# Decode attention: a unit's new-token scores, with mask and pick, issued ahead of its past scores

### Which function is being tuned?

```python
def fox_attend(q, k, v, cq, ck, q_pos, k_pos):
    s = jnp.einsum("bqhd,bkhd->bhqk", q, k) * (HEAD_DIM ** -0.5)
    bias = jnp.swapaxes(cq, 1, 2)[:, :, :, None] - jnp.swapaxes(ck, 1, 2)[:, :, None, :]
    mask = k_pos[None, :] <= q_pos[:, None]
    p = jax.nn.softmax(jnp.where(mask, s + bias, -jnp.inf), axis=-1)
    return jnp.einsum("bhqk,bkhd->bqhd", p, v)

def sb_attend(q, k, v, q_pos, k_pos):
    z = jnp.einsum("bqhd,bkhd->bhqk", q, k) * (HEAD_DIM ** -0.5)
    mask = k_pos[None, :] < q_pos[:, None]
    log_1m = jnp.where(mask, jax.nn.log_sigmoid(-z), 0.0)
    suffix = lax.cumsum(log_1m, axis=3, reverse=True) - log_1m
    a = jnp.where(mask, jnp.exp(jax.nn.log_sigmoid(z) + suffix), 0.0)
    return jnp.einsum("bhqk,bkhd->bqhd", a, v)
...
    ka_all = jnp.concatenate([ck_a, ka], axis=1)      # 2048 past keys, 16 new ones
    c_all = jnp.cumsum(jnp.concatenate([cf_a, logf], axis=1), axis=1)
    oa = fox_attend(qa, ka_all, va_all, c_all[:, p:], c_all, q_pos, k_pos)
    ob = sb_attend(qb, kb_all, vb_all, q_pos, k_pos)
```

### What was edited?

The mask matmul, the new tokens' pick (FoX alone) and the new tokens' score matmuls, which stood behind the past scores, go ahead of them, with a count of their own on `dsc_ready`. The past scores' row groups are taken in an order that ends with the group whose rows the new scores use. In a FoX unit VectorE waits for the new scores first and takes their maximum, then waits for the past scores.

```diff
             def scores(n):                     # VectorE
                 if n < DB:
-                    plain_wait(dve, dsc_ready, NC1 * (n + 1))
+                    plain_wait(dve, dsc_ready, NC1 * n + 1)
                     if n:
                         dve.wait_ge(dneg_ready, n)
+                    dve.tensor_reduce(d_max[:, 1:2], bank[:, DNEW, 0:DS], AX.X, ALU.max).then_inc(dmax_step, 1)
+                    plain_wait(dve, dsc_ready, NC1 * (n + 1))
                     dve.tensor_reduce(d_max[:, 0:1], bank[:, DSC:DSC + CH, :].rearrange("p r s -> p (r s)"), AX.X, ALU.max
                                       ).then_inc(dmax_step, 1)
-                    dve.tensor_reduce(d_max[:, 1:2], bank[:, DNEW, 0:DS], AX.X, ALU.max).then_inc(dmax_step, 1)
                     dve.wait_ge(dmax_step, 2 * n + 2)
...
             # TensorE, scores(n), behind the past's pick matmuls
+                out = bank[:, DNEW, 0:DS]
+                pe.matmul(out, tselb[:], mask[g][0:DS, 0:DS], start=True, stop=False, skip_group_check=True)
+                if g == 0:
+                    pe.matmul(out, pick_cur[:], c_hl[:, PAST:KEYS], start=False, stop=False, skip_group_check=True)
                 pe.wait_ge(qc_done, n + 1)
+                for hh in range(2):
+                    for half in range(2):
+                        for j in range(NPAIR):
+                            h = 2 * j + hh
+                            mm = pe.matmul(out[32 * j:32 * j + 32], q_t[own, half, h, :],
+                                           knT[own, g].rearrange("p (k s) -> p k s", s=32)[:, 2 * h + half, new],
+                                           start=False, stop=(hh == 1 and half == 1), skip_group_check=True)
+                mm.then_inc(dsc_ready, 1)
                 pe.wait_ge(kx_done, CH * (n + 1))
                 for hh in range(2):
                     for half in range(2):
-                        for r in range(4):
+                        for r in ((b // 2 + k) % 4 for k in (1, 2, 3, 4)):
                             rows_r = slice(32 * r, 32 * r + 32)
...
                             if hh == 1 and half == 1:
                                 mm.then_inc(dsc_ready, 1)
-                out = bank[:, DNEW, 0:DS]
-                pe.matmul(out, tselb[:], mask[g][0:DS, 0:DS], start=True, stop=False, skip_group_check=True)
-                if g == 0:
-                    pe.matmul(out, pick_cur[:], c_hl[:, PAST:KEYS], start=False, stop=False, skip_group_check=True)
-                for hh in range(2):
-                    for half in range(2):
-                        for j in range(NPAIR):
...
-                mm.then_inc(dsc_ready, 1)
```

### What does the profiler show before the change?

How to read it: one execution, slowest core, us unless ns; L and a number is a source line. 1 busy time by engine, 2 the same in 40 slices (tenths; PEclk the granted TensorE clock), 3 DMA queues, 4 the chain that set the end, 5 groups by cost and what they waited for, 6 DMA issues and landing times.

```text
span 1045.3 us, 27328 instructions
## 1 busy us (share of the span) xinstructions
PE 998.6 (96%) x11204; PEld 855.5 (82%) x11204; DVE 664.2 (64%) x982; ACT 463.9 (44%) x912; POOL 282.9 (27%) x293
## 2 busy tenths in 40 slices
PE   5899999999999999999999998999988999998997
PEld 5898779887778888988889987888776888887786
DVE  5658365644676446756556722787778877887387
ACT  5522313221122222332322322776788877887353
POOL 2300000000000001111011110441286666665497
PEclk9999999999999999999999999999999999999999
DMA  6366698688989888788889787866544242521443
GB/s 232 112 242 229 204 339 305 263 340 325 338 327 324 315 303 297 294 325 339 308 316 334 275 278 222 234 156 144 129 102 100 72 101 62 110 61 51 141 162 142
DMA packets 121473, 234.02 MB, mean 224 GB/s; under 512 B 60552, under 2 KB 91272, under 8 KB 103952
## 3 DMA queue, kind: packets, MB, share of 16 engines
q1 hardware_dynamic: 96016, 209.33, 59.2%
q10 hardware_dynamic: 25344, 23.08, 6.5%
HBM read 204.52 MB, written 27.86 MB: 222 GB/s over the span
## 4 chain that ended last, share of the span: by engine, by line
PE 77%; DVE 7%; POOL 5%; issue 5%; ACT 4%; DMA 1%; ACTq 1%; DVEq 0%; POOLq 0%; SPq 0%
PE bank L888 29%; PE bank L875 8%; PE bank L952 7%; PE bank L997 6%; PE bank L1739 5%; PE bank L1246 5%; PE bank L1222 4%; PE bank L1199 4%; PE bank L980 3%; DVE pr L1483 2%; PE bank L1261 1%; PE bank L1177 1%; DVE om L1494 1%; POOL o_nat L1914 1%; POOL m_stat L1901 1%
## 5 line engine op out<-in xcount | busy, mean ns | idle before, releaser
L888 PE MATMUL bank<-w_hi,hT_hi 128*128 128x256 f32 (+1 forms) x896 | 260.3, 291 | 3.7 <-DVE hT_lo L620 3.3
L888 PE MATMUL bank<-w_lo,hT_hi 128*128 128x256 f32 (+1 forms) x896 | 253.1, 283 | 0.3 <-issue 0.3
L888 PE MATMUL bank<-w_hi,hT_lo 128*128 128x256 f32 (+1 forms) x896 | 253.0, 282 | 0.2 <-issue 0.2
L888 PEld LDWEIGHTS bank<-w_hi,hT_hi 128*128 128x128 f32 x896 | 170.7, 190 | 10.1 <-DVE hT_lo L620 5.3
L888 PEld LDWEIGHTS bank<-w_hi,hT_lo 128*128 128x128 f32 x896 | 170.6, 190 | 0.8 <-issue 0.8
L888 PEld LDWEIGHTS bank<-w_lo,hT_hi 128*128 128x128 f32 x896 | 170.9, 191 | 0.1
L534 ACT ACTIVATE u_out<-bank 128x256 f32<-128x256 f32 x112 | 43.0, 384 | 272.2 <-PE bank L888 271.8
L730 DVE STREAM_TRANSPOSE k_buf<-k_buf 128x2048 f32<-128x2048 f32 x64 | 145.5, 2294 | 5.1 <-DMA k_buf<-in_cache_sb_k 4.7
L1604 POOL TENSOR_TENSOR pr<-pr,om 128x1023 f32<-128x1023 f32 (+3 forms) x64 | 94.6, 1485 | 66.7 <-DVE om L1494 50.5
L1222 PE MATMUL bank<-ident,pr 128*128 128x128 f32 x576 | 86.1, 277 | 5.3 <-POOL pr L1604 2.8
L1246 PE MATMUL bank<-pT,v_nat 128*64 128x128 f32 x1152 | 85.6, 280 | 0.7 <-ACT oT L1398 0.7
(11 more groups left out here) (217 smaller groups left out, 1950.1 us busy)
## 6 DMA issues: line engine op xcount, KB each, us to landing
k_buf<-in_cache_fox_k SPq DMA_DIRECT2D x32, 1024.0 KB, 9.8
v_ring<-in_cache_fox_v SPq DMA_DIRECT2D x32, 1024.0 KB, 7.9
k_buf<-in_cache_sb_k SPq DMA_DIRECT2D x32, 1024.0 KB, 8.5
v_ring<-in_cache_sb_v SPq DMA_DIRECT2D x32, 1024.0 KB, 7.8
w_raw<-in_w_in SPq DMA_DIRECT2D x14, 1024.0 KB, 9.7
out<-u_out ACTq DMA_DIRECT2D x72, 128.0 KB, 5.2
q_scratch<-u_out ACTq DMA_DIRECT2D x64, 128.0 KB, 5.5
k_nat<-out SPq DMA_DIRECT2D x32, 256.0 KB, 4.2
```

Of the source, the lines that this page charges most:

```text
L888: mm = pe.matmul(bank[:, U + i % 2, w_cols(c)], a[:, k, hcols(s)], b[c % 2][:, k, w_cols(c)], start=(k == 0 and n == 0), stop=(k == KD - 1 ...
```

### How fast was the old version?

| | us |
|---|---|
| median of three runs | 1048.91 |
| profiled execution, its own time | 1047.04 |
| span of the profile | 1045.3 |
| PE busy | 998.6 (96%) |
| PEld busy (weight loads, beside PE) | 855.5 (82%) |
| DVE busy | 664.2 (64%) |
| ACT busy | 463.9 (44%) |
| POOL busy | 282.9 (27%) |
| L952, past scores, 2048 matmuls | 72.3 |
| L965, new scores, 512 matmuls (100 to 640 us) | 7.4 |
| L737, VectorE maximum of the past, 8 | 18.3 |

### What was expected?

The prediction took TensorE's instruction stream, 96% busy, to bound the kernel where the change acts. From 1048.9 us it took 1.6 us for seams and 0.4 us for VectorE's chain, giving 1047.0 us, range 1044.3 to 1050.0 us.

### Did it help?

Run time stayed within half a per cent, up by 0.26%.

The changed kernel took 1050.94 us (median of 22 runs, 1047.89 to 1056.17), the kernel before 1048.89 us beside it: ratio 1.0026, 95% interval 1.0015 to 1.0036. The ratio goes by the fast runs alone, which leaves out one run of the kernel before (1927.34 us), and it is not the quotient of the two medians, which differ by 2.05 us. That is a small but real loss, about 2.7 us by the ratio. The forecast was 1047.0 us in a range up to 1050.0 us, so it named the wrong side.

A forecast was written before the change was run, and what follows sets the result against it.

The forecast's parts named there:

- nothing is removed: On TensorE, the mask and new scores only move within a full stream, costing about the same 0.48 us ahead of the past scores.
- a spared change between the two kinds of matmul: On TensorE, one seam between tiles and whole-array work is saved: about 0.1 us a unit, 1.6 us over 16 units.
- the wait for the long past matmuls to drain only moves: On TensorE, the 0.84 us of idle weight loading is not saved; it moves in front of the projection's next piece.
- VectorE's shorter chain: In eight units the 0.17 us maximum leaves VectorE's chain, about 0.2 us each; at most 1.0 us returned, 0.4 counted.
- TensorE's stream to set the pace: Where the change acts, TensorE is 96% busy and its instruction stream sets the pace; new scores fill no idle hole.
- the two gains: 1.6 us from spared seams on TensorE and 0.4 us from VectorE's chain, taken off 1048.9 us.
- strongest way to slower: The next piece's weight load exposes the drain: 0.2 us a unit, about 1052 us; slower by over 0.3% had chance 0.12.
- too small to tell from none: Whole kernel: about 1047 us; chances 0.64 within 0.3%, 0.24 faster and 0.12 slower by over 0.3%.

### Why was the prediction wrong?

**The main cause.** The change lost 0.26% (1.0015 to 1.0036) because TensorE ran out of instructions in the middle of the score stages, the stretches in which it makes the scores of one of the 16 units. Instructions reach TensorE in packets of 16,384 bytes, and its stops lie whole blocks of 256 instructions apart. A projection piece issues a matmul every 0.12 us, a score stage 160 of them in under 5 us, each with a weight load. So a score stage uses a packet up in about 4 us, and where a packet border falls late in a stage the next packet can come too late. In unit 10 of the changed kernel TensorE had issued all that it had 4.2 us into the stage, the packet landed at 6.05 us, and the next matmul ran at 7.48 us. Over the 16 units these stops were 3.1 us before and 8.7 us after. In the profiled execution the longest of them was followed by 3.4 us at the lower clock (0.50 granted), in which another 1.5 us were lost.

Three runs isolate it. The changed order with 82 tiny matmuls put into TensorE's idle time at the head, which only move the packet borders, took 0.9961 of the kernel before (0.9948 to 0.9974); the old stops went, and new ones came where the borders now lay. The changed order without the reloads of V, which held the instruction packets up, had 0.8 us of stops left and took 0.9915 (0.9896 to 0.9933). With VectorE's part of the change undone and TensorE's kept, the kernel took 1.0013 (0.9997 to 1.0030), but the stops stayed (7.9 us), so they are not VectorE's doing.

**Why the new order is hit harder at the same borders.** The borders lie at almost the same place of a unit's instructions in both programs, but the new order gets there sooner, because the 32 short new-token matmuls are issued in the first 0.4 us instead of the last. Without the reloads of V, where little stops it, the matmul at the border in units 9, 10, 13 and 15 started 3.76, 4.72, 2.63 and 4.51 us into the stage in the old order and 3.12, 4.21, 2.04 and 3.66 us in the new one: 0.5 to 0.85 us sooner. Unit 15 shows it cleanly: the packet landed 2.66 us into the stage before and 2.70 us after the change. TensorE went on 1.3 to 1.5 us after a landing wherever it stopped inside a unit, so here at about 4.0 us, and that was in time for the old order (4.51) and some 0.3 us late for the new one (3.66), whose stage took 0.31 us more than undisturbed. In units 9, 10 and 13 the packet itself also landed 0.9 to 1.6 us later into the stage than before. In unit 10 that was 6.05 us in one profile of the new order and 4.80 us in another that differed in VectorE's part alone, against 4.49 us before; how much of this lateness the order causes, and how much differs from execution to execution, stays open.

The Trainium skill, "Runtime: NRT & Kernel Launch", section "Instruction fetch mechanics", states that instructions are refilled in 16 KiB blocks of 256 while the current block runs, and that the cost of crossing a border is mostly hidden. The block size agrees with the packets and with the 256-instruction spacing of the stops here; "mostly hidden" does not hold where a border falls late in one of these stages: single borders cost up to 3.7 us.

**Step by step.**

- On TensorE it forecast that nothing is removed and that a spared change between the two kinds of matmul gives about 0.1 us a unit, 1.6 us in all. This was right: undisturbed stages went from 6.20 to 6.08 us and from 4.87 to 4.75 us, 0.125 us a unit, 2.0 us in all. It also held that the wait for the long past matmuls to drain only moves; TensorE's weight loads stood 0.84 us for it before and after.
- From VectorE's shorter chain it counted 0.4 us. This was wrong; the chain returned nothing that TensorE's waits show. The small maximum did leave the chain, but TensorE's wait for the softmax was 3.7 us over five units before, after, and with VectorE's part undone. In a unit where TensorE waited 1.25 us, ScalarE had first to copy a projection piece and started the exponentials 0.49 us after that copy, in both kernels; the maximum had been ready before the copy.
- It took TensorE's stream to set the pace and added the two gains up as the whole change. This step failed. It took for granted that TensorE always has its next instruction, and so put the idle time by "issue" at nothing. The profile of before already showed otherwise: in unit 10 the stage took 6.10 us instead of 4.87, with 1.04 us of "issue" idle in the midst of matmuls that wait for nothing, and units 1 and 2 had 0.9 us each. The prediction looked at waits for other engines and passed over the waits for none. The missing term was +5.6 us in the stages, with 1.5 us more at the lower clock in the profiled execution, against -2.0 us of true gain.
- Its strongest way to slower was that the next piece's weight load exposes that drain, at 0.2 us a unit. That was the wrong mechanism, and its cost did not come. The rival that came true, a late instruction packet in a stage that now issues its shortest matmuls first, was not on the list.
- It called the change too small to tell from none, and gave 0.64 to a change within 0.3%. The size fits (0.26%) by luck: a gain of 2.0 us met a larger loss that it did not know of. That the gain is the 2.0 us of its sum is luck too, since the order gave all of it and VectorE nothing.

**What is not settled.** Why the packets land later in some executions than in others is open, and so is what brought the clock down: it fell behind unit 10 in the changed kernel (a stop of 2.68 us) and with VectorE's part undone (1.59 us), but not behind a stop of 1.83 us at the end of unit 14 in the kernel with the 82 tiny matmuls at its head. That the new order would beat the old one in equal conditions rests on the 0.125 us of every undisturbed unit. In times, two pairs of new and old order point that way with overlapping intervals: 1.0062 against 1.0082 with the borders moved by satisfied waits at the head, 0.9915 against 0.9932 without V's reloads.

### What carries over to other kernels?

In a stretch where an engine issues hundreds of short instructions in a few microseconds while the DMA engines are busy (0.94 of the time from the start of unit 10's stage until its packet began to move), its instruction supply is a resource like any other: look for idle time by "issue" in the midst of a loop's matmuls, and see whether the stops lie 256 instructions apart. Before an order is judged by a loss of some tenths of a per cent in such a stretch, move the packet borders by some instructions in idle time and measure again; here that was worth 6.3 us (1050.9 to 1044.6), three times the 2 us that the order itself saves where nothing stops it. With its short instructions first a burst reaches a border late in it sooner, here by 0.5 to 0.85 us, and a packet that was just in time can then be late.

### What did the runs show of the hardware that was not expected?

- In the stopped units of the kernels before and after TensorE went on 1.3 to 1.5 us after the packet had landed, however long it had stood: 1.43 us in unit 10 of both.
- An instruction packet moves in 0.9 to 2.0 us once it starts, but with V's loads in the queues it starts late: in unit 10 of the changed kernel it began to move 5.17 us after the start of the stage and landed at 6.05 us, without the loads 1.55 and 2.42 us.
- Waits long satisfied are not free on TensorE: 164 instructions of waits at the head ran from 1.6 to 19.3 us, 0.11 us each, and put the first unit back by 11 us (114.3 to 125.5 us), while 164 instructions of tiny matmuls and weight loads ran from 1.6 to 6.0 us, inside the idle time, and left it at 114.9 us.
- A stop of TensorE may cost more than its own length: behind 2.68 us without a matmul in unit 10 the granted clock was 0.50 (1.2 GHz) for 3.4 us (451.9 to 455.3), and the work behind the unit took 1.5 us longer than in the kernel with the 82 tiny matmuls, which had no stop there. That the stop brought the clock down is not shown.
